# First block of a two-block network on one core: attention of two heads at a time, the softplus sum moved from GpSimd to VectorE, and the order of the work changed

**Trace summary.** One profiled execution on the slowest core, in us unless ns is written; L12 is line 12 of the kernel. 1 busy time (PEld: TensorE's weight loads), 2 busy tenths in 40 slices (PEclk: granted clock), 3 DMA queues, 4 the chain that ended last, 5 costly groups with the idle time before them and its releaser, 6 DMA issues.

```text
span 1500.7 us, 22578 instructions
## 1 busy us (share of the span) xinstructions
PE 1481.1 (99%) x8801; PEld 1274.3 (85%) x8801; DVE 1058.5 (71%) x1378; ACT 810.3 (54%) x1072; POOL 27.6 (2%) x50
## 2 busy tenths in 40 slices
PE   8999999999999999999999999999999999999998
PEld 7988988888888889977888888888889877888886
DVE  7999766667666576976866557666577876856666
ACT  7887553434444455775554445544456665554443
POOL 2001000000000001000000000000001000000000
PEclk9999999999999999999999999999999999999999
DMA  9423556657465676534646676365775535546653
GB/s 256 144 87 111 179 173 196 196 179 246 168 201 187 195 230 176 157 111 140 202 136 199 192 221 225 114 221 175 239 223 150 169 85 164 174 159 198 202 173 107
DMA packets 198823, 264.85 MB, mean 176 GB/s; under 512 B 14186, under 2 KB 159972, under 8 KB 198756
## 3 DMA queue, kind: packets, MB, share of 16 engines
q1 hardware_dynamic: 198692, 263.91, 55.3%
q10 hardware_dynamic: 64, 0.02, 0.0%
HBM read 262.86 MB, written 1.05 MB: 176 GB/s over the span
## 4 chain that ended last, share of the span: by engine, by line
PE 88%; DVE 3%; ACT 0%; issue 0%; DVEq 0%; ACTq 0%
PE bank L473 46%; PE bank L547 23%; PE bank L551 12%; PE bank L2212 2%; PE bank L2226 1%; PE bank L2241 1%; PE bank L913 1%; DVE wl L438 1%; PE bank L2216 0%; PE bank L2243 0%; PE bank L2249 0%; PE bank L2315 0%; PE bank L1759 0%; PE bank L2361 0%; DVE act_out L1538 0%
## 5 line engine op out<-in xcount | busy, mean ns | idle before, releaser
L438 DVE TENSOR_TENSOR wl<-raw,wh 128x2048 fp32r<-128x2048 f32 (+3 forms) x237 | 514.5, 2185 | 169.9 <-ACT wh L431 168.6
L431 ACT CAST wh<-raw 128x2048 fp32r<-128x2048 f32 (+4 forms) x238 | 428.2, 1813 | 110.5 <-PE bank L473 107.7
L547 PE MATMUL bank<-u_parts,wh 128*128 128x512 f32 x1520 | 380.0, 392 | 0.1
L547 PEld LDWEIGHTS bank<-u_parts,wh 128*128 128x128 f32 x1520 | 276.4, 189 | 52.4 <-issue 0.8
L473 PE MATMUL bank<-wh,u_parts 128*128 128x512 f32 (+1 forms) x792 | 228.0, 365 | 1.2 <-DVE u_parts L987 1.2
L551 PEld LDWEIGHTS bank<-u_parts,wl 128*128 128x128 f32 x1520 | 207.3, 190 | 14.9
L551 PE MATMUL bank<-u_parts,wl 128*128 128x256 f32 x1520 | 211.9, 282 | 0.0
L473 PE MATMUL bank<-wh,hh 128*128 128x512 f32 x440 | 172.2, 391 | 0.5
L473 PE MATMUL bank<-wl,hh 128*128 128x512 f32 x440 | 171.8, 390 | 0.0
L473 PE MATMUL bank<-wh,hl 128*128 128x512 f32 x440 | 171.2, 389 | 0.0
L473 PEld LDWEIGHTS bank<-wh,u_parts 128*128 128x128 f32 x792 | 142.2, 189 | 23.4 <-DVE u_parts L987 1.4
(11 more groups left out here) (394 smaller groups left out, 1731.4 us busy)
## 6 DMA issues: line engine op xcount, KB each, us to landing
raw<-ffn_wg SPq DMA_DIRECT2D x44, 1024.0 KB, 5.3
raw<-ffn_wu SPq DMA_DIRECT2D x44, 1024.0 KB, 5.3
raw<-ffn_wd SPq DMA_DIRECT2D x44, 1024.0 KB, 5.0
raw<-w_ff SPq DMA_DIRECT2D x32, 1024.0 KB, 5.3
raw<-w_in SPq DMA_DIRECT2D x28, 1024.0 KB, 5.4
raw<-w_out SPq DMA_DIRECT2D x12, 1024.0 KB, 5.0
raw<-w_gate SPq DMA_DIRECT2D x8, 1024.0 KB, 5.9
raw<-w_in SPq DMA_DIRECT2D x16, 512.0 KB, 7.5
```

The lines of the kernel that those rows point to most:

```text
L431: ins = act.copy(dst, src)
L438: ins = dve.tensor_tensor(dst, src, upper.bitcast(F32), ALU.subtract)
L547: return pe.matmul(two(bank[b + f]), slab_view(wh, slot, KD, WCOLS)[:, k, f * P:(f + 1) * P], u_parts[:, k, :, :], start=k == 0, stop=Fals ...
```

**Timings so far.**

| | before |
|---|---|
| time, median of 3 runs | 1502.64 us |
| profiled execution, first to last instruction | 1500.7 us |
| busy over the span: TensorE / VectorE / ScalarE / GpSimd | 1481.1 / 1058.5 / 810.3 / 27.6 us |
| chain of waits, share of TensorE / VectorE | 88% / 3% |
| granted TensorE clock, mean | 0.999 |
| GpSimd's adds of the attention | 8, the first at 59.75 us, the last at 143.45 us, mostly 1.0 us each |
| ScalarE's absolute value, 128x384, in 70 to 155 us | 496 ns each |

**Task.**

```python
proj = u @ w_in[l]
u_ssm, q, k, v = jnp.split(proj, [D_SSM, D_SSM + D_ATTN, D_SSM + 2 * D_ATTN], axis=-1)
y_ssm = s5_branch(u_ssm, A_re[l], A_im[l], log_dt[l], B_re[l], B_im[l], C_re[l], C_im[l],
                  D_skip[l], w_glu[l], b_glu[l])       # complex recurrence, then gelu, then a gated product
...
# stick-breaking attention, for each head
z = jnp.einsum('bqhd,bkhd->bhqk', q_blk, kf) * scale
mask = key_pos[None, :] < q_pos[:, None]
log_fail = jnp.where(mask, jax.nn.log_sigmoid(-z), 0.0)
after = lax.cumsum(log_fail, axis=3, reverse=True) - log_fail
log_w = jax.nn.log_sigmoid(z) + after
w = jnp.where(mask, jnp.exp(log_w), 0.0)
out = jnp.einsum('bhqk,bkhd->bqhd', w, vf)
...
gates = jax.nn.sigmoid((u @ w_gate[l] + b_gate[l]))
g_ssm, g_attn = jnp.split(gates, 2, axis=-1)
merged = g_ssm * (y_ssm @ w_up_ssm[l]) + g_attn * (y_attn @ w_up_attn[l])
h = h + merged @ w_out[l]
```

**Change tried.** The heads are taken in pairs. Both z of a pair lie in banks 2 and 3 and are read by one instruction of 2x384 words. The matmuls of the two heads follow each other directly, on row halves of the array for z and on column halves for the product with v. The relu and the GpSimd add become one VectorE instruction, max(z, 0) + log. The branch's y moves from bank 3 to bank 7. The order of calls on TensorE, ScalarE and VectorE is changed to fit; the second block gets one wait on GpSimd.

```diff
-        at_abs, at_pos, at_sp, at_w = (small[:, 2048 + ATT * i:2048 + ATT * (i + 1)] for i in range(4))
+        at_sp, at_w = (small[:, 2048 + 2 * ATT * i:2048 + 2 * ATT * (i + 1)].rearrange("p (e c) -> p e c", e=2) for i in range(2))
+        z_pair = banks[:, 2:4, 0:ATT]
+        PAIRS = HEADS // 2
...
-        def b1_pool(pool):
-            for h in range(HEADS):
-                pool.wait_ge(ln_done, h + 1)
-                if h >= 1:
-                    pool.wait_ge(tri_done, h)
-                pool.tensor_tensor(at_sp, at_pos, at_abs, ALU.add).then_inc(sp_done, 1)
...
+        def pe_z(pe, j):
+
+            if j == 0:
+                for b_ in range(2):
+                    pe.wait_ge(lin_free[b_], 3)
+            else:
+                pe.wait_ge(w_exp, j)
+            for e in range(2):
+                pe.matmul(bank[2 + e][:, 0:T], kT[head_rows(e), j, 0:P], qT[head_rows(e), j, :], start=True, stop=True,
+                          skip_group_check=True)
+            for e in range(2):
+                pe.matmul(bank[2 + e][:, T:ATT], kT[head_rows(e), j, P:T], qT[head_rows(e), j, P:T], start=False, stop=True,
+                          skip_group_check=True)
...
-            link(act.activation(at_abs, bank[b][:, 0:ATT], ACT.Abs))
-            act.activation(at_pos, bank[b][:, 0:ATT], ACT.Relu).then_inc(z_read, 1)
-            link(act.activation(at_abs, at_abs, ACT.Exp, scale=-1.0))
-            act.activation(at_abs, at_abs, ACT.Ln, bias=1.0).then_inc(ln_done, 1)
...
+            act.wait_ge(z_done, j + 1)
+            link(act.activation(at_sp, z_pair, ACT.Abs))
+            link(act.activation(at_sp, at_sp, ACT.Exp, scale=-1.0))
+            act.activation(at_sp, at_sp, ACT.Ln, bias=1.0).then_inc(ln_done, 1)
+
+        def dve_softplus(dve, j):
+            dve.wait_ge(ln_done, j + 1)
+            dve.scalar_tensor_tensor(out=at_sp, in0=z_pair, scalar=0.0, in1=at_sp, op0=ALU.max, op1=ALU.add).then_inc(sp_done, 1)
...
@@ b1_pe, the end of the stage @@
             pe_slab1(pe, 14, 0)
-            pe_tri(pe, 5)
             pe_y(pe, 2)
             pe_slab1(pe, 14, 1)
-            pe_tri(pe, 6)
-            pe_av(pe, 5)
             pe_bu(pe, 14, 15)
-            pe_z(pe, 7)
+            pe_av(pe, 3)
             pe_slab1(pe, 15, 0)
-            pe_av(pe, 6)
-            pe_tri(pe, 7)
             pe_slab1(pe, 15, 1)
-            pe_av(pe, 7)
             pe_y(pe, 3)
...
@@ b1_dve, from state 3 on @@
             dve_state(dve, 2)
+            dve_softplus(dve, 0)
             dve_state(dve, 3)
...
             dve_state(dve, 6)
+            dve_softplus(dve, 1)
             dve_o(dve, 0)
...
             dve_state(dve, 8)
+            dve_split(dve, 12)
+            dve_softplus(dve, 2)
             dve_state(dve, 9)
-            dve_split(dve, 12)
+            dve_o(dve, 1)
...
             dve_state(dve, 11)
+            dve_softplus(dve, 3)
+            dve_o(dve, 2)
             dve_split(dve, 14)
             dve_split(dve, 15)
             dve_state(dve, 12)
             dve_state(dve, 13)
-            dve_o(dve, 2)
             dve_y(dve, 2)
+            dve_split(dve, N_UP1)
+            dve_o(dve, 3)
             dve_state(dve, 14)
             dve_state(dve, 15)
-            dve_split(dve, N_UP1)
-            dve_o(dve, 3)
             dve_y(dve, 3)
```

More of the change, by code:

```diff
@@ L1109, in hybrid_ssm_attention_kernel @@
         (prep_dve, prep_act, bt_in, bt_taken, ph_ready, ph_done, bu_done, bu_free, prod_done, y_done,
-         y_taken, gelu_h, gelu_l, z_done, z_read, ln_done, sp_done, tri_done, w_exp, av_done,
+         y_taken, gelu_h, gelu_l, z_done, ln_done, sp_done, tri_done, w_exp, av_done,
          o_half, o_taken, glu_sig, glu_y, glu_h, glu_l, pair_read, merged_sum, merged_h, merged_l,
@@ L1113, in hybrid_ssm_attention_kernel @@
             "prep_dve", "prep_act", "bt_in", "bt_taken", "ph_ready", "ph_done", "bu_done", "bu_free",
-            "prod_done", "y_done", "y_taken", "gelu_h", "gelu_l", "z_done", "z_read", "ln_done", "sp_done",
+            "prod_done", "y_done", "y_taken", "gelu_h", "gelu_l", "z_done", "ln_done", "sp_done",
             "tri_done", "w_exp", "av_done", "o_half", "o_taken", "glu_sig",
@@ L1258, in b1_sp @@
             sp.wait_ge(glu_l, 2)
-            sp.wait_ge(av_done, HEADS)
+            sp.wait_ge(av_done, PAIRS)
             gain_loads(sp, BIG["mlp1"])
@@ L1508, in pe_y @@
         def pe_y(pe, i):
-            if i >= 1:
-                pe.wait_ge(y_taken, i)
+            pe.wait_ge(vec2_read, 1) if i == 0 else pe.wait_ge(y_taken, i)
             pe.wait_ge(prod_done, 4 * i + 4)
@@ L1515, in pe_y @@
                     j = s % 4
-                    mm = pe.matmul(bank[3][32 * j:32 * j + 32, 0:T], c_t[c][:, s, :], prod[s % 4][:, q, :], start=n == 0, stop=n == 3)
+                    mm = pe.matmul(bank[7][32 * j:32 * j + 32, 0:T], c_t[c][:, s, :], prod[s % 4][:, q, :], start=n == 0, stop=n == 3)
                     if n == 3:
@@ L1547, in dve_y, with head_rows @@
             dve.wait_ge(y_done, 4 * i + 4)
-            dve.scalar_tensor_tensor(out=us[:, i, :], in0=us[:, i, :], scalar=v1("D_skip")(i), in1=bank[3][:, 0:T],
+            dve.scalar_tensor_tensor(out=us[:, i, :], in0=us[:, i, :], scalar=v1("D_skip")(i), in1=bank[7][:, 0:T],
                                      op0=ALU.mult, op1=ALU.add).then_inc(y_taken, 1)
[L1552 to L1558, removed]
+        def head_rows(e):
+            return slice(64 * e, 64 * e + 64)
@@ L1568, in pe_z @@
-            for c in (0, T):
-                mm = pe.matmul(bank[b][:, c:c + P], identb[:, :], earlier[:, :], start=False, stop=True,
-                               skip_group_check=True)
[L1571 to L1584, removed]
+            else:
[6 more added lines that the diff above has]
+                          skip_group_check=True)
@@ new lines, in pe_z, with pe_tri @@
+            for e in range(2):
+                for c in (0, T):
+                    mm = pe.matmul(bank[2 + e][:, c:c + P], identb[:, :], earlier[:, :], start=False, stop=True,
+                                   skip_group_check=True)
+            mm.then_inc(z_done, 1)
+        def pe_tri(pe, j):
+            pe.wait_ge(sp_done, j + 1)
+            for e in range(2):
+                pe.matmul(bank[2 + e][:, 0:T], suffix[:, :], at_sp[:, e, 0:T], start=False, stop=True, skip_group_check=True)
+                pe.matmul(bank[2 + e][:, P:T], minus1[:, :], at_sp[:, e, T:ATT], start=False, stop=True, skip_group_check=True)
+                mm = pe.matmul(bank[2 + e][:, T:ATT], suffix[:, :], at_sp[:, e, T:ATT], start=False, stop=True,
+                               skip_group_check=True)
+            mm.then_inc(tri_done, 1)
@@ L1585, in pe_av @@
+        def pe_av(pe, j):
+            pe.wait_ge(w_exp, j + 1)
+            if j == 0:
                 for b_ in range(2):
                     pe.wait_ge(lin_free[b_], 4)
-            if h % 2 == 0 and j >= 1:
+            else:
                 pe.wait_ge(o_taken, j)
[L1589 to L1592, removed]
@@ L1594, in act_softplus @@
-        def act_softplus(act, h):
-            link = lambda ins: chain(act, act_n, act_chain, ins)
[L1596 to L1599, removed]
-            link(act.activation(at_abs, bank[b][:, 0:ATT], ACT.Abs))
-            act.activation(at_pos, bank[b][:, 0:ATT], ACT.Relu).then_inc(z_read, 1)
-            link(act.activation(at_abs, at_abs, ACT.Exp, scale=-1.0))
-            act.activation(at_abs, at_abs, ACT.Ln, bias=1.0).then_inc(ln_done, 1)
@@ L1605, in act_weights @@
[L1605 to L1609, removed]
+            c = [slice((2 * j + e) * HD, (2 * j + e + 1) * HD) for e in range(2)]
+            for e in range(2):
+                pe.matmul(bank[6][head_rows(e), 0:T], v_tok[:, 0, c[e]], at_w[:, e, 0:T], start=True, stop=True,
+                          skip_group_check=True)
@@ new lines, in pe_av, with act_softplus @@
+            for e in range(2):
+                mm = pe.matmul(bank[6][head_rows(e), P:T], v_tok[:, 1, c[e]], at_w[:, e, T:ATT], start=False, stop=True,
+                               skip_group_check=True)
+            mm.then_inc(av_done, 1)
+        def act_softplus(act, j):
+            link = lambda ins: chain(act, act_n, act_chain, ins)
+            act.wait_ge(z_done, j + 1)
+            link(act.activation(at_sp, z_pair, ACT.Abs))
+            link(act.activation(at_sp, at_sp, ACT.Exp, scale=-1.0))
+            act.activation(at_sp, at_sp, ACT.Ln, bias=1.0).then_inc(ln_done, 1)
@@ L1611, in act_o, with act_weights @@
+        def dve_softplus(dve, j):
+            dve.wait_ge(ln_done, j + 1)
+            dve.scalar_tensor_tensor(out=at_sp, in0=z_pair, scalar=0.0, in1=at_sp, op0=ALU.max, op1=ALU.add).then_inc(sp_done, 1)
+        def act_weights(act, j):
+            act.wait_ge(tri_done, j + 1)
+            if j >= 1:
+                act.wait_ge(av_done, j)
+            act.activation(at_w, z_pair, ACT.Exp).then_inc(w_exp, 1)
```

(86 more changed lines are left out.)

**Predicted.** VectorE was taken to bound the first block, TensorE the end behind the up-projection. VectorE's sum (+0.3 us), the tail (+2.2 us) and some tenths of waiting for the logarithm led to 1505.0 us, range 1500.5 to 1508.0.

**After the run.** About level: a run takes 0.25% more time than it did.

| | before | after |
|---|---|---|
| time, median of 10 runs each | 1502.92 us (1502.62 to 1504.22) | 1506.90 us (1505.84 to 1507.28) |
| profiled execution, first to last instruction | 1500.7 us | 1504.1 us |

The ratio is 1.0025, 95% interval 1.0017 to 1.0032: the change costs 4.0 us. First the page's busy times of the changed kernel, and its window of the stage in the form of the earlier trace rows. The window ends where the state tiles end, at 152.7 us.

A forecast was written before the change was run, and what follows sets the result against it.

The forecast's parts named there:

- VectorE sets the stage, and what the other engines save goes idle: First block, 40 to 153 us: VectorE busy 110.1 of 113 us; TensorE's some 5 us saved mostly becomes idle time.
- VectorE's own sum: VectorE, first block: 3.5 us of GpSimd hold-ups removed, four sums of about 0.95 us (3.8 us) added, net +0.3 us.
- The tail: Ahead of the up-projection: states end 2.5 us later, y stands bare, up-projection begins about 155.3 instead of 153.07 us, +2.2 us.
- y, 2.0 us with its hand-over: Last state contraction on TensorE, ahead of the up-projection: claimed to take 2.0 us including hand-over once it stands bare.
- Mostly turns into more idle time: TensorE and ScalarE, first block: what pairing saves, some 5 us on TensorE, was claimed to become mostly more waiting.
- wait for ScalarE's logarithm: VectorE's queue: waits four times for the logarithm; where ScalarE is late, some tenths of a us allowed in all.
- The way to the other side: VectorE's inputs come early and the GpSimd round trip cost more than shown: up-projection 3 us sooner, 1499.5 us; faster 0.14.

**Why the prediction was right in its mechanism and short by the clock.**

The main cause of the measured 4.0 us (1506.90 against 1502.92 us) is the new order at the end of VectorE's part of the stage: the split of the up-projection's slab and the last head output now stand ahead of the last two state tiles. The last state contraction on TensorE, y, which had run under that split, therefore stands bare ahead of the up-projection, which costs some 1.9 us at full clock, and it runs at half clock after a long idle time, which costs some 1.7 us more. With that order put back and 30 matmuls of zeros ahead of y in TensorE's idle time, the changed kernel, pairs and sums and all, took 1503.30 us against 1502.83 us for the kernel before (ratio 1.0003, 0.9994 to 1.0012). The kernel before with nothing but the split of the up-projection's slab moved ahead of the last two state tiles took 1505.81 against 1502.64 us.

**VectorE sets the stage, and what the other engines save goes idle: right.** TensorE's busy time over the whole kernel fell by 4.1 us and ScalarE's by 14.8 us, and nothing came of it. The groups by line show the saving, from 60 to 175 us: the products with v before, two groups, and after (count | busy us, mean ns):

```profile
L1590 PE MATMUL bank<-small,tmp 128*64 128x256 f32 x16 | 5.2, 404 | 0.0
...
L1591 PE MATMUL bank<-small,tmp 128*64 128x128 f32 x16 | 3.1, 273 | 0.0
```

```profile
L1586 PE MATMUL bank<-small,tmp 128*64 128x256 f32 x16 | 2.6, 404 | 0.0
...
L1589 PE MATMUL bank<-small,tmp 128*64 128x128 f32 x16 | 1.6, 273 | 0.0
```

One matmul takes as long as it did, 404 ns; two now share that time on column halves, and 8.3 us became 4.2 us. The Trainium skill, page "TensorE: Matmul & The Clock Gate", Part 3, says that matmuls packed on parts of the array run concurrently; the trace agrees. z halves likewise on row halves. TensorE's busy time from the first state tile to the up-projection fell from 103.69 to 99.16 us though y took 1.6 us longer, so some 6 us were saved where 5 were forecast. Most of it went into the wait for VectorE's last product of the state tiles, which grew from 1.27 to 7.82 us: by 4.4 us because TensorE was through with its work earlier (144.97 against 149.36 us), and by 2.2 us because the states ended later.

**VectorE's own sum comes out even: right.** Forecast were 3.5 us removed and four sums of 0.95 us added. The trace has 0.950 us for each sum, 3.8 us. The two scans and the first product of each state fell from 36.2 us to 32.8 us over the sixteen tiles, 3.5 us. The removed part is time for which GpSimd's add held VectorE up, as in these lines of the kernel before (both engines):

```profile
80.00 0.42 DVE L1535 TENSOR_TENSOR stat<-act_out,hid 128x256 f32<-128x256 f32 x1
80.32 1.01 POOL L1317 TENSOR_TENSOR small<-small 128x384 f32<-128x384 f32 x1 [9.58 <-PE bank L1578]
80.45 1.44 DVE L1537 TENSOR_TENSOR_SCAN act_out<-cols,stat 128x256 f32<-128x256 f32 x1
81.81 0.66 DVE L1538 TENSOR_TENSOR_SCAN act_out<-cols,stat 128x256 f32<-128x256 f32 x1
```

```profile
113.00 2.28 DVE L438 TENSOR_TENSOR wl<-raw,wh 128x2048 fp32r<-128x2048 f32 x1
113.39 2.77 POOL L1317 TENSOR_TENSOR small<-small 128x384 f32<-128x384 f32 x1 [10.75 <-ACT small L1603]
```

Where the add was first, the scan behind it took 1.44 us in place of 0.69. Where VectorE's split was first, GpSimd's add took 2.77 us in place of 1.0 and VectorE lost nothing. The Trainium skill, page "SBUF — State Buffer", section "SBUF: two separate sides", says that the two engines share a pair of ports under an exclusive lock, which a VectorE instruction with two SBUF inputs needs too against a GpSimd instruction that reads SBUF, and which whoever starts first holds for the whole instruction. Scan, split and add are such instructions, and both cases agree with it (1.44 us for the scan, 2.77 us for the add).

**The tail: right in mechanism, mis-sized.** The prediction said that the states end 2.5 us later (at 153.3 us, which has the 0.3 us net of VectorE's own sum on top), that y, 2.0 us, then stands bare ahead of the up-projection, and that the up-projection starts 2.2 us later. Counted from VectorE's first instruction of the state tiles (45.68 us before, 45.38 after), the states did end 2.5 us later (104.79 us before, 107.27 after), y did stand bare, and the up-projection started 3.6 us later (107.39 us before, 110.98 after), because y took not 2.0 but 3.6 us. The failing step is "y, 2.0 us with its hand-over": the duration was taken over from a place where TensorE had been idle for 1.27 us and set into one with 7.82 us of idle time in front. The granted clock fell from 1.00 to 0.50 some 4.5 us into that time and stayed there for all of y. With 50 matmuls of zeros in the gap and all else as in the change, y's matmuls took 0.41 us again, the up-projection followed the last state after 2.0 us in place of 3.7, and the kernel took 1505.06 us (against 1502.64 us before), +2.4 us in place of +4.0. So the clock cost 1.6 to 1.7 us. The Trainium skill, page "TensorE: Matmul & The Clock Gate", Part 1, says that a clock gate halves TensorE's clock when the engine has been idle and releases it once it has been busy again; these traces agree (0.50 from the idle time on, or from just behind it, and 1.00 again once TensorE had been at work).

**"Mostly turns into more idle time": right, and no further.** The prediction did not ask what that idle time does. With VectorE's order put back and nothing filled, the work saved on TensorE still left 5.29 us of idle time, y ran at 0.50, and the kernel took 1504.72 us against 1502.64: there the saving did harm. But in the change as it stands the order alone would have been enough: in the kernel before with only the split moved nothing was saved on TensorE, the idle time was 3.37 us, and the clock fell all the same, early in y.

**The forecast of 1505.0 us was 1.9 us low.** In the profiled executions the stretch from the first state tile to the up-projection grew by 3.6 us, of which 1.7 us is the clock, for which the forecast had nothing, and 1.9 us the tail at full clock (by how much the stretch grew with the gap filled), for which it had 2.2, VectorE's sum included; VectorE's queue shows no wait for ScalarE's logarithm, for which some tenths had been allowed. So one miss was hidden in a small part by the others. The profiled execution of the changed kernel took 1506.06 us, though, 0.8 us under the median of 1506.90. Five of its ten runs showed a mean granted clock of 0.997 and took 1505.84 to 1506.85 us, the other five 0.995 or 0.996 and 1506.96 to 1507.28 us; that TensorE ran at half clock for longer in these is likely, but no trace of them shows where. Two more terms are read from medians alone: y standing bare at full clock, 1.3 us, by the kernel before with the split moved, but not the last head output of 0.34 us, and 20 matmuls of zeros in its gap (1504.16 against 1502.83 us), and the 0.5 us by which the changed kernel with order and clock mended stays above the kernel before. The latter is inside the interval of no difference, and its trace has nothing of it between the first state tile and the up-projection (107.36 against 107.39 us); whether it is there at all is open.

**The way to the other side did not come.** It needed inputs that reach VectorE earlier to shorten its work; from 40 to 153 us VectorE had waited only 1.0 us for other engines before, so there was next to nothing to shorten.

**What to carry to other kernels.**

Work taken from an engine that waits for another one buys nothing, and if it bunches the idle time into one gap, what runs right behind the gap may run at half clock: read the granted clock in windows of a microsecond, and price that work at the clock it will get. Before moving a piece ahead of the chain that sets the end, look at what ran beside it: here y's 2.0 us were free while they ran under the split of 2.2 us, and moving the split only laid y bare. Where a gap can't be closed, even matmuls of zeros kept the clock at 1.00 here, in gaps of 3.4 to 7.8 us; spreading TensorE's own work over the gap may do the same, which no run tried.

**What the runs showed of the hardware.**

With 3.37 us of idle time ahead of y (the kernel before, only the split moved) the granted clock fell to 0.50, and it fell not in the gap but about 0.3 us after TensorE had resumed. With 5.29 us (the change with its order put back) and 7.82 us (the change) it fell in the gap, about 4 and 4.5 us after its start. Ahead of y, gaps of 0.79, 1.27, 1.70 and 1.82 us left it at 1.00. Half clock then lasted some 5.5 us after TensorE had resumed behind the gap of 5.29 us, and some 3.5 us behind that of 7.82 us.

In the kernel before, GpSimd's add at 69.74 us did not hold up VectorE's two products with one operand in PSUM (0.69 and 0.68 us, as always); the one at 80.32 us held up a scan, with both inputs in SBUF, by 0.75 us.
